# Moving the gate activations' split parts by 192 bytes, and two ScalarE jobs by one tile, in a two-block transformer kernel

### What is the reference?

```python
proj = u @ w_in                                   # 2048 -> 2 x 2048
xb, gate = proj[..., :LRU_WIDTH], proj[..., LRU_WIDTH:]
xc = conv_1d(xb, conv_w) + conv_b                 # depthwise, 4 taps
xblk = xc.reshape(bn, s, LRU_BLOCKS, LRU_BLOCK_W)  # 8 blocks of 256
r = sigmoid(einsum('bsnc,ncd->bsnd', xblk, w_r) + b_r)
i = sigmoid(einsum('bsnc,ncd->bsnd', xblk, w_i) + b_i)
log_a = -LRU_C * r * softplus(-lam)
a = exp(log_a)
bterm = sqrt(-expm1(2.0 * log_a)) * (i * xc)
h = scan(a, bterm)                                # h[t] = a[t] h[t-1] + bterm[t]
y = h * silu(gate)
return y @ w_out
```

### What does the change do?

The buffers `xc`, `xc_hi`, `xc_lo`, `t_buf`, `r_buf`, `i_buf` and `a_buf` lie 192 bytes higher, so that `xc_hi` and `xc_lo` start at 64 modulo 256 bytes. ScalarE's silu of the gate comes two steps behind the gate's evacuation in place of one. ScalarE's high part of g, until now in the step of VectorE's product g, comes a step later, and so does VectorE's low part; for the last quarter the product itself comes a step earlier, so that its low part keeps its step.

```diff
@@ follow
         for b in range(2):
-            p.at(step + (11, 11, 13, 9)[c] + b, "gated", 2 * c + b)
+            p.at(step + (11, 11, 13, 8)[c] + b, "gated", 2 * c + b)
     elif name == "gate":
-        p.at(step + 1, "silu", args[1])
+        p.at(step + 2, "silu", args[1])
     elif name == "gated":
-        p.at(step + 1, "g_low", args[0])
+        p.at(step + 1, "g_high", args[0])
+        p.at(step + 2, "g_low", args[0])
@@ build
         p_hi, p_lo = pair("p", 2, o + 2048)
-        o += 4160 - 2048
+        o += 4160 - 2048 + 192
         xc = at("xc", [P, 4, T], F32, o + 2048)
         xc_hi, xc_lo = pair("xc", 4, o + 6144)
         t_buf = at("t_buf", [P, 4, T], F32, o + 6144)
@@ scalar_program
-            def gated(n):
+            def g_high(n):
                 e.wait_ge(g_made.sem, g_made.at(n))
                 e.activation(flat(g_hi[:, 2 * n:2 * n + 2, :]), tmp[2 + n % 2][:, :], ACT.Copy
                              ).then_inc(g_hi_made.up(n), 1)
@@
-                    elif name == "gated":
-                        gated(*args)
+                    elif name == "g_high":
+                        g_high(*args)
```

### Where does the old version spend its time?

One profiled execution on the slowest core, in us unless ns is written; L12 is line 12 of the kernel. 1 busy time (PEld: TensorE's weight loads), 2 busy tenths in 40 slices (PEclk: granted clock), 3 DMA queues, 4 the chain that ended last, 5 costly groups with the idle time before them and its releaser, 6 DMA issues.

```text
span 1905.9 us, 34505 instructions
## 1 busy us (share of the span) xinstructions
PE 1896.5 (100%) x15096; PEld 1829.6 (96%) x15096; DVE 1169.9 (61%) x1389; ACT 964.8 (51%) x1214; POOL 0.2 (0%) x4
## 2 busy tenths in 40 slices
PE   9999999999999999999999999999999999999998
PEld 9999999999999999999999999999988899998886
DVE  6777777765876656555556554875544445554555
ACT  6777755654454544444444445565444445444443
POOL 0000000000000000000000000000000000000000
PEclk9999999999999999999999999999999999999999
DMA  8566565657555656666665655576555566665554
GB/s 276 177 195 191 185 216 181 204 188 210 180 165 167 197 191 197 191 197 191 193 195 182 206 196 191 167 222 197 191 188 185 195 192 195 193 196 191 196 191 143
DMA packets 192967, 367.12 MB, mean 193 GB/s; under 512 B 11536, under 2 KB 19248, under 8 KB 192688
## 3 DMA queue, kind: packets, MB, share of 16 engines
q1 hardware_dynamic: 190016, 360.67, 59.4%
q10 hardware_dynamic: 2800, 4.25, 1.0%
HBM read 361.20 MB, written 3.67 MB: 191 GB/s over the span
## 4 chain that ended last, share of the span: by engine, by line
PE 99%; DVE 0%; issue 0%; DVEq 0%; ACT 0%
PE acc L2015 93%; PE misc L2015 6%; PE misc L2380 0%; PE misc L2357 0%; DVE y L1866 0%; DVE y L1821 0%; DVE tmp L1866 0%; DVEq L528 0%; DVE u_hi L1553 0%; DVE tmp L1551 0%; ACT rstd_col L1225 0%; DVE w_hi L1880 0%; ACT tmp L1217 0%; DVE rstd_col L1860 0%; DVEq L1550 0%
## 5 line engine op out<-in xcount | busy, mean ns | idle before, releaser
L1352 DVE TENSOR_TENSOR w_lo<-stage,w_hi 128x1024 fp32r<-128x1024 f32 (+1 forms) x682 | 827.7, 1218 | 665.7 <-ACT w_hi L850 664.5
L850 ACT ACTIVATE w_hi<-stage 128x1024 fp32r<-128x1024 f32 (+1 forms) x682 | 716.1, 1056 | 761.7 <-PE acc L2015 721.5
L2015 PE MATMUL acc<-u_hi,w_hi 128*128 128x256 f32 x3056 | 844.3, 277 | 0.0
L2015 PE MATMUL acc<-u_hi,w_lo 128*128 128x256 f32 x3056 | 841.8, 276 | 0.0
L2015 PE MATMUL acc<-u_lo,w_hi 128*128 128x256 f32 x3056 | 841.1, 276 | 0.0
L2015 PEld LDWEIGHTS acc<-u_hi,w_hi 128*128 128x128 f32 x3056 | 572.2, 188 | 2.8 <-issue 1.6
L2015 PEld LDWEIGHTS acc<-u_hi,w_lo 128*128 128x128 f32 x3056 | 572.4, 188 | 0.0
L2015 PEld LDWEIGHTS acc<-u_lo,w_hi 128*128 128x128 f32 x3056 | 571.6, 188 | 0.0
L2015 PE MATMUL acc<-w_hi,hid_hi 128*128 128x512 f32 x512 | 200.0, 391 | 0.0
L2015 PE MATMUL acc<-w_hi,hid_lo 128*128 128x512 f32 x512 | 199.3, 389 | 0.0
L2015 PE MATMUL acc<-w_lo,hid_hi 128*128 128x512 f32 x512 | 199.2, 389 | 0.0
(11 more groups left out here) (269 smaller groups left out, 2083.0 us busy)
## 6 DMA issues: line engine op xcount, KB each, us to landing
stage<-in_w_up SPq DMA_DIRECT2D x128, 512.0 KB, 3.8
stage<-in_w_down SPq DMA_DIRECT2D x128, 512.0 KB, 4.0
stage<-in_w_in SPq DMA_DIRECT2D x104, 512.0 KB, 3.5
stage<-in_w_gate SPq DMA_DIRECT2D x96, 512.0 KB, 3.8
stage<-in_a_in SPq DMA_DIRECT2D x63, 512.0 KB, 4.4
stage<-in_w_branch SPq DMA_DIRECT2D x48, 512.0 KB, 4.6
stage<-in_a_out SPq DMA_DIRECT2D x32, 512.0 KB, 4.6
stage<-in_ple_gate SPq DMA_DIRECT2D x32, 512.0 KB, 4.5
```

What stands on the lines that cost most here:

```text
L850: e.activation(w_hi[:, buf, tile.shift + a:tile.shift + b], stage[:, slot, a:b], ACT.Copy).then_inc(w_hi_made.up(n, h), 1)
L1352: e.tensor_tensor(w_lo[:, buf, to], stage[:, slot, a:b], as32(w_hi[:, buf, to]), ALU.subtract).then_inc(w_lo_made.up(n, h), 1)
L2015: return e.matmul(o_, lhs, rhs, start=start, stop=stop, skip_group_check=True)
```

### What were the times without the change?

| | |
|---|---|
| time, median of 3 | 1910.6 us (1910.29 to 1910.67) |
| profiled execution | 1907.67 us, span 1905.9 us |
| PE busy | 1896.5 us (100%), granted clock 0.999 |
| DVE busy | 1169.9 us (61%) |
| ACT busy | 964.8 us (51%) |
| DMA | 367.12 MB, 193 GB/s |
| chain that ended last | PE 99% |

### Did it help?

About level: a run takes 0.18% more time than it did.

| | before | changed |
|---|---|---|
| time, median (lowest to highest), 19 runs each | 1909.45 us (1908.19 to 1911.13) | 1913.03 us (1908.68 to 1915.99) |
| profiled execution | 1907.67 us, span 1905.9 us | 1912.69 us, span 1910.9 us |
| chain that ended last | PE 99% | PE 95%, DVE 2%, ACT 1% |

The ratio changed to before is 1.0018, 95% interval 1.0012 to 1.0024: slower by 3.6 us at the median, and spread over 7.3 us where the kernel before has 2.9 us. The three runs of the kernel before that were known at the time of the prediction (median 1910.6 us) lie in the upper part of its 19. The granted clock is 0.999 in both.

What follows compares the result with a forecast made beforehand. TensorE was taken as the limit, on 99% of the chain that ended last. From 1910.6 us, 1.3 us for the address and zero for ScalarE's waits gave 1909.3 us; the forecast was 1909.4 us, between 1908.3 and 1911.0.

Steps and rivals of the forecast that it cites:

- The 192 block matmuls on xc: Gate blocks on TensorE: 120 ns each against 113 ns on u; if the start address is the cause, 1.3 us go.
- the block form: Other possible cause of the slower xc matmuls, the shape of block tiles: nothing gained, 1910.6 us, held the less likely.
- Only what shortens the distance between matmuls or opens a gap moves the end: TensorE between 60 and 270 us: its matmuls follow each other without a gap, on 99% of the chain that ended last.
- The sum: Forecast arithmetic for the whole kernel: 1910.6 - 1.3 = 1909.3 us, or 1910.6 us if the address isn't the cause.
- ScalarE's shorter waits: ScalarE's 17.1 us before g_hi and 5.0 us before silu mostly vanish; worth zero, since TensorE doesn't wait for it.
- The strongest way to the other side: VectorE's earlier last-quarter product waits for the scan or delays low weight parts; TensorE stops one or two 1.2 us operations: 1911.5 us.
- Within 0.2% has 93%: Chance given to a whole-kernel time within 0.2% of before; faster by over 0.2% had 4%, slower 3%.
- the term of the address: The saving from moving xc's start address: 192 x 6.6 ns = 1.3 us on TensorE's block matmuls.
- the rival's 1911.5 us: Time forecast if VectorE's earlier last-quarter product made TensorE stop for one or two VectorE operations of 1.2 us.

### Why the prediction missed

The main cause of the measured outcome: TensorE's stream, in which each matmul has its weight load (LDWEIGHTS) in front, has two paces in this kernel, 113.3 and 117.8 ns from one 128x256 matmul to the next, at a granted clock of 1.00 both times. It comes out of a pause at one of them and keeps it up to the next pause, or to matmuls of another kind. Before the change the gate blocks on xc, which read their moving operand at 128 modulo 256 bytes and took 120 ns each, ended a stretch of 117.8 ns when it met them (all three times that the traces show it); what followed ran at 113.3 ns. The change aligned them, and so a slow stretch that begins at the pause near 204 us now runs to 300 us: 815 matmuls x 4.4 ns = 3.6 us (95.87 us in the trace with silu put back, 92.26 us in that with the address alone, for the same matmuls). With xc at its old place the slow pace ran there over 119 matmuls, 0.5 us. With the last quarter's blocks alone put off alignment, the changed kernel's median fell from 1913.59 to 1910.82 us.

The slow pace is the size of the loss; silu's move is what brought the median to it. With silu alone put back the median was 1907.55 us, 2.0 us below the kernel before. silu's move costs 1.4 us directly, in two waits of TensorE, and comes with more runs in the upper groups. In the two profiled executions, 5.0 us apart, the parts are: 3.6 us for the slow pace behind 204 us, 1.0 us for the slow pace on 239 matmuls before 41 us (which nothing of the change touches, and which is luck of that run), 1.4 us for the waits, 0.2 us for the first weights, and -1.3 us for the faster xc blocks with the 23 matmuls in front of one of them.

Point by point:

- *The 192 block matmuls on xc take 120 ns because of their start address, and 1.3 us go with it.* Right in mechanism and size (1.2 us in the traces). Moved, they take 113.3 ns (276 ns recorded, from 283) where the stream is at its faster pace, 5.44 us for 48 in place of 5.76. The pool blocks on d, of the same form and not moved, stayed at 283 ns, which settles that the address is the cause and the block form is not. The page "SBUF — State Buffer" of the Trainium skill, in "Operand start alignment", asks only for a multiple of the element size and says that this is about legality and not speed; here a legal address cost 6.7 ns a matmul. Not foreseen was that the slow blocks also ended slow stretches, so that more was lost with them than won.

- *Only what shortens the distance between matmuls or opens a gap moves the end; from 60 to 270 us there is no gap, and everything else keeps its pace.* This is the step that failed. The sum took 113 ns as a fixed property of the matmuls on u and g, and left out that a distance can also grow: at 117.8 ns the same matmuls cost 0 to 3.6 us more behind the pause near 204 us alone, and 1.0 us on the 239 matmuls from 13 to 41 us (one of the seven traces had that). The trace of before held signs to the contrary. It has three short pauses, near 120, 170 and 203 us, 0.5 us together, and behind the first of them matmuls on u stand 118 ns apart. At 296.37 us matmuls on p, aligned, do too. The page "TensorE: Matmul & The Clock Gate" of the Trainium skill ("Wait — 56ns, not 53.3ns?") gives one distance for back-to-back matmuls on a warm array, N / 2.4 GHz and about 2.5 ns; by that the estimate for 256 columns is 109 ns. No run here shows that value, and that section does not speak of two paces.

- *ScalarE's shorter waits are worth nothing, and TensorE doesn't wait for it.* The first half was slightly off. The later high part of g cut ScalarE's waits for it from 17.1 to 3.2 us, and with it TensorE's short pauses near 120 and 170 us went, 0.3 us together in the kernel before and 0.4 us with the address alone. The lowest runs agree: 1906.96 us with this move and the address, 1907.52 us with the address alone. The second half failed for silu. Its old place hid a table load of 1.28 us in a wait of 2.5 us for the gate's evacuation. A step later it follows the split of xc, itself late, and load and silu (2.3 us) stand before the next weight tile: w_hi began at 114.0 us in place of 110.7 us (1.0 us of that is the lag that this trace had before), w_lo came late, and TensorE lost 0.9 us near 116 us and again near 166 us, where the kernel before lost 0.2 us near 120 us and again near 170 us. With the old order of silu these waits are gone, and the lowest run falls from 1908.68 us to 1906.96 us, by 1.7 us.

- *The strongest way to the other side is VectorE's product of the last quarter, a step earlier, at 1911.5 us.* It did not come: no wait on w_lo lies there, and the pause near 204 us, 0.24 us, is in the kernel before too (0.22 us near 203 us). The kind of harm was right (w_lo late, TensorE stopped for it), the operation was another one.

- *Within 0.2% has 93%.* The ratio, 1.0018, lies inside that bound, at its edge. The range, 1908.3 to 1911.0 us, did not hold the time: it holds the term of the address and stops short of the rival's 1911.5 us, and nothing in it stands for runs that spread over 7.3 us. The base of the sum, 1910.6 us from three runs that agreed within 0.4 us, was itself 1.2 us above the median of 19. So a measured 1909.4 us would have meant no gain at all, and to call the prediction right for it would have been luck.

Why the changed kernel meets the slower pace so often is argued, not shown. With silu put back, six of eleven runs were within 0.6 us of the lowest; in the changed kernel, five of 30 were, and the others 1.3 us or more above it. Each wait on w_lo is a pause, after which the pace can be another: in one trace TensorE came out of the wait near 115 us at 117.8 ns and kept it for 105 us. The changed kernel has three pauses between 47 and 300 us, as has the one with the address alone, and that with silu put back has one; where they stand and how many there are fits the groups of runs, but no trace of a run above 1913 us was taken. What decides which pace is taken at a pause stays open: pauses of 0.25 us near 203 and 204.7 us led to 113 ns in the kernel before and to 118 ns in the kernel with the new order alone.

A pause is not the only thing that sets the pace. The kernel puts two kinds of small matmuls, four at a time, into the stream, and the profile shows no wait of TensorE there. The trace of before, the first of the places:

```profile
39.79 0.50 PE L2015 MATMUL misc<-ones,squares 128*128 128x1 f32 x4
...
45.89 0.61 PE L2015 MATMUL misc<-cst,rstd_col 128*128 128x128 f32 x4
```

Behind the four with one column the stream ran at 117.8 ns, and behind the four with 128 columns at 113.3 ns, at four places (near 40, 296, 411 and 1251 us and 3 to 6 us later) in each of the seven traces, 28 times of 28. So the slower pace can also be ended on purpose, by the xc blocks or by such a group; whether a group of these behind the pause near 204 us would save its 3.6 us was not tried.

### What carries over to other kernels?

Where TensorE is the limit, compare the start addresses of the moving operands modulo 256 bytes (64 took 113.3 ns here, 128 took 120.0 ns), but count the pauses of the stream first: each can leave it at the slower of two paces, and an oddity that costs 1.3 us can be what limits a loss of 3.6 us. Short pauses don't stand in the list of waits; look for them in the starts of the matmuls. Before moving an activation function by a tile, look where its table load hides; a wait of ScalarE that hides one is not spare. And when a change acts on a stream of thousands of matmuls, compare the distance between starts over long stretches of the two traces, and the spread of many runs, before trusting a sum of microseconds.

### What did the runs show of the hardware?

- Two paces of one stream: 113.3 and 117.8 ns for fp32r matmuls with 128x256 moving operands and a weight load each, recorded durations of 276 and 281 ns, granted clock 1.00. The slower was kept over 887 matmuls (115.3 to 219.8 us, the kernel with the last blocks moved), tile boundaries included.
- Four matmuls of 128x1 in the stream leave it at 117.8 ns, four of 128x128 at 113.3 ns: 28 of 28 each, in seven traces.
- A moving operand at 128 modulo 256 bytes gives 120.0 ns (283 ns recorded), and 48 such matmuls end the slower pace; seen three times, and with aligned blocks the slower pace passed through them in four traces.
- An ACT_TABLE_LOAD takes 1.28 us, and an activation that waits for nothing else starts 0.01 us behind it.
